# Multiplying the means of a convolution's layer norm in groups of three tiles

### Which function is being tuned?

```python
def layer_norm(x, g, b):
    mu = jnp.mean(xf, axis=-1, keepdims=True)
    xc = xf - mu
    y = xc * lax.rsqrt(jnp.mean(xc * xc, axis=-1, keepdims=True) + EPS)
    return y * g + b

def conformer_conv(h, n_seg, w_pw1, b_pw1, w_dw, b_dw, ln_g, ln_b, w_pw2, b_pw2):
    u = h @ w_pw1 + b_pw1
    a, gate = jnp.split(u, 2, axis=-1)
    u = a * jax.nn.sigmoid(gate)
    u = dwconv(u, w_dw) + b_dw          # width 31, inside segments of 64 tokens
    u = jax.nn.silu(layer_norm(u, ln_g, ln_b))
    return u @ w_pw2 + b_pw2
...
x = x + g2 * sq_relu_mlp(modulate(rms_norm_2(x, norm2_g), sh2, s2), w1, w2)
```

### What does the change do?

In `means`, a tile that is ready is no longer multiplied alone: unless `hurry` is set, the generator waits until three tiles are ready (or all that are left, if fewer), and then writes up to three `mean` pieces in a row. With eight tiles to a half that is three, three and two. The modelled time on TensorE changes as well: from 4 passes for each mean to 2 passes for each mean and 2 for each group. The instructions of a mean stay what they were.

```diff
+TOGETHER = 3
@@ means(h)
             ready = [f for f in left if (f, h) in co_done and (now["pe"] > co_done[f, h] + LATE[h] + POOL_LATE * (f in BY_POOL[h]) or hurry[0])]
             if ready:
-                f = min(ready, key=lambda f: co_done[f, h])
-                left.remove(f)
-                piece("mean", f, h, len(left))
-                now["pe"] += 4 * pace[0]
+                if len(ready) < min(TOGETHER, len(left)) and not hurry[0]:
+                    yield
+                    continue
+                for f in sorted(ready, key=lambda f: co_done[f, h])[:TOGETHER]:
+                    left.remove(f)
+                    piece("mean", f, h, len(left))
+                    now["pe"] += 2 * pace[0]
+                now["pe"] += 2 * pace[0]
             yield
```

### What did one profiled run look like?

The page is one execution under the profiler, slowest core; times in us unless marked ns, Lnnn a source line. Parts: engine busy times, 40 slices in busy tenths (PEclk is TensorE's granted clock), DMA queues, the critical chain, the costliest instruction groups (busy, mean ns, idle before and its releaser), DMA issues.

```text
span 1999.7 us, 26668 instructions
## 1 busy us (share of the span) xinstructions
PE 1966.9 (98%) x10026; PEld 1652.0 (83%) x10026; DVE 1256.5 (63%) x2095; ACT 852.9 (43%) x1431; POOL 924.1 (46%) x583
## 2 busy tenths in 40 slices
PE   9999999999999999999999999999999999999997
PEld 7988988988988888888878777777788888888886
DVE  7255455436546365655569988896561845788856
ACT  6433331343543532221445557575643534334321
POOL 3511111112121334343438986686443855877850
PEclk9999999999999999999999999999999999999998
DMA  5301101011021596866435543344457896454432
GB/s 190 106 22 53 51 25 53 32 55 42 22 65 45 179 329 220 271 237 224 127 128 194 184 138 109 119 130 142 143 166 284 305 294 208 136 185 135 142 113 84
DMA packets 94079, 284.38 MB, mean 142 GB/s; under 512 B 10592, under 2 KB 10976, under 8 KB 93824
## 3 DMA queue, kind: packets, MB, share of 16 engines
q1 hardware_dynamic: 70768, 240.20, 35.7%
q10 hardware_dynamic: 23184, 42.48, 6.1%
HBM read 223.39 MB, written 59.24 MB: 141 GB/s over the span
## 4 chain that ended last, share of the span: by engine, by line
PE 86%; DVE 5%; ACT 4%; issue 3%; DMA 1%; POOL 1%; SPq 0%; POOLq 0%; DVEq 0%; ACTq 0%
PE B L1776 43%; PE B L2006 13%; PE B L1955 10%; PE B L1839 7%; PE B L1877 4%; PE B L1904 1%; PE B L1901 1%; PE B L1907 1%; DMA RAW<-wall 1%; DVE HB L2547 1%; PE B L1940 1%; PE B L2081 1%; PE B L1924 1%; PE B L1864 1%; PE B L1916 1%
## 5 line engine op out<-in xcount | busy, mean ns | idle before, releaser
L1776 PE MATMUL B<-HB,WH 128*128 128x512 f32 x2976 | 952.7, 403 | 6.3 <-ACT HB L2206 3.7
L1776 PEld LDWEIGHTS B<-HB,WH 128*128 128x128 f32 x2976 | 549.8, 189 | 130.0 <-issue 18.6
L1776 PE MATMUL B<-HB,WL 128*128 128x512 f32 x1472 | 576.0, 392 | 1.8 <-POOL WL L3122 1.8
L3122 POOL TENSOR_TENSOR WL<-RAW,WH 128x1024 fp32r<-128x1024 f32 x132 | 320.0, 2429 | 349.8 <-ACT WH L2206 348.1
L2206 ACT ACTIVATE WH<-RAW 128x1024 fp32r<-128x1024 f32 (+1 forms) x201 | 204.8, 1024 | 312.9 <-DMA RAW<-wall 292.9
L1776 PEld LDWEIGHTS B<-HB,WL 128*128 128x128 f32 x1472 | 277.7, 189 | 62.2 <-POOL WL L3122 3.1
L3120 POOL TENSOR_TENSOR WL<-RAW,WH 128x512 fp32r<-128x512 f32 x80 | 110.3, 1404 | 309.4 <-ACT WH L2206 309.4
L2547 DVE SCALAR_TENSOR_TENSOR B<-UP,vec,B 128x512 f32<-128x512 f32 x308 | 206.3, 748 | 0.0
L2547 DVE SCALAR_TENSOR_TENSOR RES<-B,modv,RES 128x512 f32<-128x512 f32 x204 | 148.2, 744 | 80.2 <-PE B L2006 57.7
L1839 PE MATMUL B<-WH,HB 128*128 128x256 f32 x768 | 153.2, 297 | 0.0
L3104 POOL TENSOR_TENSOR small<-small 128x4 f32<-128x4 f32 (+2 forms) x36 | 38.5, 1071 | 212.2 <-DVE small L2550 211.8
(11 more groups left out here) (271 smaller groups left out, 3339.4 us busy)
## 6 DMA issues: line engine op xcount, KB each, us to landing
RAW<-wall SPq DMA_DIRECT2D x172, 512.0 KB, 3.8
MODRAW<-wmod ACTq DMA_DIRECT2D x96, 256.0 KB, 5.2
WH<-parts SPq DMA_DIRECT2D x32, 512.0 KB, 3.3
WL<-parts SPq DMA_DIRECT2D x32, 512.0 KB, 4.2
hscr<-HR ACTq DMA_DIRECT2D x64, 256.0 KB, 3.1
HQ<-hscr SPq DMA_DIRECT2D x32, 512.0 KB, 6.4
SUMW<-wall SPq DMA_DIRECT2D x28, 512.0 KB, 7.5
sums<-SUMR SPq DMA_DIRECT2D x25, 512.0 KB, 6.0
```

What stands on the lines that cost most here:

```text
L1776: i = pe.matmul(bank, a[:, ks], hb(part, k, h), start=k == 0 and n == 0, stop=k == 7 and n == last)
L3122: i = po.tensor_tensor(lo, raw, hi.bitcast(F32), ALU.subtract)
```

### What were the times without the change?

| | us |
|---|---|
| median of 3 runs | 1993.73 (1992.58 to 2003.08) |
| the profiled execution's own time | 2001.52 |
| its span in the profile | 1999.7 |
| PE busy | 1966.9 (98%) |
| DVE busy | 1256.5 (63%) |
| POOL busy | 924.1 (46%) |
| ACT busy | 852.9 (43%) |

### What happened to the run time?

About level: a run takes 0.27% more time than it did.

The changed kernel takes 2002.21 us, the median of 20 runs (1997.97 to 2007.95); the kernel before takes 1996.48 us over 20 runs (1992.58 to 2003.08). The ratio is 1.0027, 95% interval 1.0019 to 1.0035: 5.4 us slower (3.8 to 7.0).

The account below looks back on a forecast made before the run. The prediction took TensorE, busy 98% of the span, to bound the kernel. It counted 1 us lost and 0.2 us gained for 1994.5 us, range 1990 to 2000 us, with 0.86 on within 0.5%.

Parts of the forecast that it names:

- 1 us lost and 0.2 us gained: Whole kernel: 1 us lost by norm steps coming later, 0.2 us gained from fewer format switches, giving 1994.5 us.
- the ten switches between formats: On TensorE, sixteen means become six groups; ten format switches fall away at 0.01 to 0.03 us each, giving 0.1 to 0.3 us.
- The rival that the grouping itself costs time: Experiments' rival: last means coming together and three slow products in a row cost the time; groups kept, ratio 1.0019 to 1.0035.
- the lag: Modelled TensorE clock falls behind by about 4.5 us in all; pieces waiting for it move later by up to half in each half.
- the rule that the last two means go together: At each half's end, the last two means come together behind the later tile; the sum is complete one mean, 0.87 us, later.
- most should be hidden behind other products: Some delay of the norm may reach the second product, which needs the normalized tiles; most is hidden; 1 us counted lost.
- The prediction's own way to a slower end: Both norm chains slip about 3 us, TensorE waits at both second products, reordered taps and splits add as much: about 2005 us.

### Why was the prediction wrong?

The change made the kernel 5.4 us slower, 2002.21 to 1996.48 us (ratio 1.0027, 1.0019 to 1.0035). The prediction was 1994.5 us, at most 2000, with 1 us lost and 0.2 us gained. Of the 7.7 us between forecast and measurement, 2.75 us lie in the base and not in the mechanism: it started from 1993.73 us, the median of three runs, where 20 runs of the same kernel give 1996.48 us. Nearly all of the rest is the loss, 5.4 us for a net 0.8 us. On the base of the forecast the same loss would have ended near 1999 us, inside its range; its mechanism was off all the same. (A k step, below, is the three passes of one product over 128 rows of the weights, 0.68 us of TensorE; the row is that of the inverse deviations, which every tile of the norm needs; the second product is the one that reads the normalized tiles.)

**The main cause.** The new charge for a mean, not the grouping. The plan books 22 passes for the eight means of a half where it booked 32, while TensorE still takes 0.86 us for each mean in a group and 0.87 us for a lone one. So the planned clock falls some 2.3 us behind that of the plan before in each half (10 passes at 0.23 us), everything that waits for that clock is placed behind more products, and too few are left for the time in which the norm's chain of VectorE, GpSimd and ScalarE runs: in the first half one k step instead of five, and TensorE waited 2.55 us for the row. With the groups kept and each mean charged 4 passes again the loss vanished (ratio 1.0006, 0.9996 to 1.0016); with no groups and the cheap charge alone the kernel was 12 us slower (1.0061, 1.0047 to 1.0075); with groups and cheap charge but margins short enough to put the steps back, the loss vanished again (1.0005, 0.9995 to 1.0015).

**Right: the price of the means.** The prediction took from two float32 products one behind the other that each of the ten switches between formats that fall away gives back 0.01 to 0.03 us. A mean measured 0.86 us grouped and 0.87 us alone, 0.01 us less. The rival that the grouping itself costs time is out, too: with the groups kept and 4 passes charged for each mean, the kernel is level with the kernel before.

**Right in kind: the planned clock.** The prediction named the lag and sized it at half of 4.5 us for each half. In the plan's list the eighth mean of the first half moved by 4 k steps, 2.7 us at 0.68 us each, one of them by the rule that the last two means go together and three by the charge (with the groups kept and 4 passes charged it moved by 1). In the second half it moved by 9, or 6.1 us: 3 by the rule and 6 by the charge. The second was far under-sized, because nothing between the halves makes up for the lag of the first: in the plan, at the same k step ahead of the second half's first mean, the clock still stands 2.3 us behind that of the plan before, so the end of the second norm is moved by the whole 4.5 us and not by half of it.

**The step that failed.** The prediction let the norm's steps come later and then wrote: "most should be hidden behind other products". The loss was held to be 1 us; between the same products of the two traces it is 2.86 us in the first half and 1.99 us in the second. The prediction asked whether TensorE had work in general (busy 98%) and not how much of it stood in the one place that counts. The trace of the kernel before had the answer: from the sum of squares at 1193.78 us to the row at 1198.13 us stood exactly five k steps, and the operand of the row was ready 1.4 us before it was used (VectorE ends it at 1196.75 us):

```profile
1196.06 0.69 DVE L2544 TENSOR_TENSOR LNDG<-ident,small 128x512 f32<-128x512 f32 x1 [1.13 <-POOL small L3104]
```

So the slack was 1.4 us, two k steps, and a move by four (2.7 us) had to show, as 1.3 us of waiting at the least. The products that moved ahead of the norm were not lost, but they no longer stood where TensorE needed them. In the second half the slack was larger, 11 k steps between the row and the second product, and a move by 9 still used it up: waits of 0.98 and 0.85 us there. The prediction's own way to a slower end, that both chains slip by about 3 us and TensorE waits at both second products, was the nearer account; the wait of the first half came earlier than it had it, at the row, and of the as much again that it added for reordered taps and splits the rows show 1.3 us, told next.

**Two terms were missing.** First, GpSimd's queue: with the sum four k steps later, the split of the next weights stood ahead of the roots, and they began 2.51 us after the sum instead of 1.22 us. By these rows that is 1.3 us of the 2.55 us that TensorE waited for the row. The other kernels bear it out: with the cheap charge and no groups the split stands there too, the roots begin 3.37 us after the sum, and TensorE waited 2.71 us although two k steps were left to it; in both kernels without the loss they begin 1.2 us after the sum. Second, the clock. After the wait the granted clock was 0.54 in the 3.5 us that follow (windows of the trace after):

```profile
1195.50:1199.00 3.50, 3.41 (x4) 0.89 (x4) 1.75 (x3) 1.00 (x2) 0.00 (x0) 0.54 0.07 28
```

That is TensorE at its lower level, 1.2 GHz, for most of that stretch; the row and the float32 product behind it start 1.57 us apart there, against 0.86 us at 2.4 GHz before. Most of this is swallowed, since the second product waits for the tiles anyway: from the row to the first product it takes 4.16 us, against 3.82 us before, so 0.3 us. With the 2.55 us of waiting this makes the 2.86 us of the first half. The Trainium skill, "TensorE: Matmul & The Clock Gate", section "Part 1: The HAM clock gate", says that an idle array goes to half its clock and that activity brings it back; this trace agrees in kind, with 0.54 after 2.55 us of waiting.

**What stays open.** How the 5.4 us divide beyond the 4.85 us found between the same products: the rest is within the interval and has no cause shown. The share of GpSimd's queue is worked out from the rows; no run changes it alone. How often the clock drops after the wait in other executions of the changed kernel is not known; only their mean granted clock is on record, with a median of 0.994 over 20 runs, against 0.995 over 23 runs of the kernel before.

### What carries over to other kernels?

Where a list of instructions is laid out in advance from modelled times, the charge for an instruction is part of the program: book less than the chip takes, and every step that waits for that clock moves, though no instruction has changed. To price such a move, look at the one gap in which the busiest engine waits for a chain of the others, count the work that stands in it and the time by which the chain's last operand is early; here that was five k steps and 1.4 us of slack, and it could be read before the run. Then ask whether anything sets the planned clock right again, since a lag that is not made up adds to the next one. Compare such traces from the same instruction to the same instruction, not by their spans.

### What did the runs show of the hardware?

A wait of 2.55 us on TensorE was followed by a granted clock of 0.54, while one of 1.94 us ahead of the second product, in the kernel before, was not (1.00 from 1190 to 1230 us). The length of the wait does not decide it alone: in the execution before, a wait of 1.0 us that ended at 1033.4 us was followed by a clock of 0.50 from 1036 to 1040 us, and after the same wait of 1.0 us in the execution after the clock stayed at 1.00. All five profiled executions have this wait; after it the clock dropped in two of them, that of the kernel before and that of the kernel with the cheap charge alone (0.57 from 1031 to 1039 us). In the kernel with the cheap charge alone, waits of 2.99 and 2.38 us, with one row between them, were followed by a clock of 0.53 from 1427 to 1438 us, in which a k step took 1.28 instead of 0.68 us; so the waits cost more than their own time, and this kernel lost 8.0 us in its second half, where the waits make 5.4 us.
